# The mixer's first two weight tiles on the input ahead of its norm, and the next two tiles chunk by chunk

**Trace summary.** One profiled execution on the slowest core, in us unless ns is written; L12 is line 12 of the kernel. 1 busy time (PEld: TensorE's weight loads), 2 busy tenths in 40 slices (PEclk: granted clock), 3 DMA queues, 4 the chain that ended last, 5 costly groups with the idle time before them and its releaser, 6 DMA issues.

```text
span 2382.9 us, 49563 instructions
## 1 busy us (share of the span) xinstructions
PE 2316.4 (97%) x19159; PEld 2208.4 (93%) x19159; DVE 1039.5 (44%) x1894; ACT 744.6 (31%) x1113; POOL 952.3 (40%) x507
## 2 busy tenths in 40 slices
PE   7999999899998999999999999999999899999998
PEld 7999999889866999999999999998997589999998
DVE  5323324689363432332442332354965614233334
ACT  4222222532453422122342122144225425212223
POOL 3433434346504344344443343433762045344342
PEclk8999999999999999999999999999999999999999
DMA  4433323223687132232332332322338852233231
GB/s 131 121 92 103 104 80 102 54 63 99 217 266 234 54 105 80 78 106 78 98 88 80 103 98 82 97 65 63 81 92 277 264 163 81 71 97 96 71 97 55
DMA packets 333242, 261.38 MB, mean 110 GB/s; under 512 B 35126, under 2 KB 286768, under 8 KB 333104
## 3 DMA queue, kind: packets, MB, share of 16 engines
q1 hardware_dynamic: 330814, 254.60, 35.9%
q0 software_dynamic: 1920, 4.59, 0.5%
q10 hardware_dynamic: 386, 0.52, 0.1%
HBM read 250.86 MB, written 8.85 MB: 109 GB/s over the span
## 4 chain that ended last, share of the span: by engine, by line
PE 91%; POOL 2%; ACT 2%; DVE 2%; issue 1%; DMA 1%; SPq 1%; POOLq 0%; DVEq 0%; ACTq 0%
PE ps L1437 81%; PE ps L1733 2%; PE ps L1753 1%; PE ps L1834 1%; PE ps L1823 1%; PE ps L1815 1%; PE ps L1792 1%; SPq L476 1%; DMA vp<-in_cache_v 1%; PE ps L1597 1%; POOL w_lo L899 0%; DVE normed L1081 0%; PE ps L1610 0%; ACT h_hi L625 0%; DVE rms L1071 0%
## 5 line engine op out<-in xcount | busy, mean ns | idle before, releaser
L899 POOL TENSOR_TENSOR w_lo<-raw,w_hi 128x1024 fp32r<-128x1024 f32 (+1 forms) x336 | 811.7, 2429 | 1301.0 <-ACT w_hi L585 1296.3
L1437 PE MATMUL ps<-h_hi,w_hi 128*128 128x272 f32 x3904 | 801.9, 289 | 24.5 <-POOL w_lo L899 10.5
L1437 PE MATMUL ps<-h_lo,w_hi 128*128 128x272 f32 x3904 | 796.4, 288 | 0.8 <-DVE cat L1336 0.8
L1437 PE MATMUL ps<-h_hi,w_lo 128*128 128x272 f32 x3776 | 782.6, 289 | 0.0
L1437 PEld LDWEIGHTS ps<-h_hi,w_hi 128*128 128x128 f32 x3904 | 611.2, 189 | 33.8 <-issue 25.6
L1437 PEld LDWEIGHTS ps<-h_lo,w_hi 128*128 128x128 f32 x3904 | 611.0, 189 | 2.6 <-issue 1.8
L1437 PEld LDWEIGHTS ps<-h_hi,w_lo 128*128 128x128 f32 x3776 | 590.9, 189 | 0.0
L585 ACT ACTIVATE w_hi<-raw 128x1024 fp32r<-128x1024 f32 (+1 forms) x336 | 340.0, 1037 | 263.5 <-DMA raw<-in_ffn_gate 176.9
L1126 DVE SCALAR_TENSOR_TENSOR xT<-ps,xT 128x544 f32<-128x544 f32 x352 | 251.0, 723 | 175.8 <-PE ps L1437 174.9
L635 ACT ACTIVATE silu<-silu 128x544 f32<-128x544 f32 x88 | 58.0, 660 | 760.2 <-DVE silu L1114 760.2
L1437 PE MATMUL ps<-act_hi,w_lo 128*128 128x272 f32 x1408 | 291.5, 288 | 0.0
(11 more groups left out here) (240 smaller groups left out, 1583.6 us busy)
## 6 DMA issues: line engine op xcount, KB each, us to landing
raw<-in_ffn_gate SPq DMA_DIRECT2D x88, 512.0 KB, 3.8
raw<-in_ffn_up SPq DMA_DIRECT2D x88, 512.0 KB, 3.8
raw<-in_ffn_down SPq DMA_DIRECT2D x88, 512.0 KB, 3.6
kp<-in_cache_k SPq DMA_DIRECT2D x128, 256.0 KB, 3.9
vp<-in_cache_v SPq DMA_DIRECT2D x128, 256.0 KB, 4.9
raw<-in_w_in SPq DMA_DIRECT2D x48, 512.0 KB, 3.8
raw<-in_w_o SPq DMA_DIRECT2D x16, 512.0 KB, 6.5
kipages<-in_cache_kidx SPq DMA_DIRECT2D x128, 32.0 KB, 1.8
```

Of the source, the lines that this page charges most:

```text
L899: pool.tensor_tensor(w_lo[:, c % 6, 0:n], raw[:, c % 3, 0:n], w_hi[:, c % 6, 0:n].bitcast(F32), ALU.subtract).then_inc(units_split, 1)
L1437: ins = pe.matmul(out[:, hf, :], w, x[:, HT * hf:HT * (hf + 1)], start=first and w is w0 and x is xh, stop=last and w is w1)
```

**Starting point.**

- time, median of 3 runs (lowest to highest): 2382.47 us (2382.31 to 2383.11)
- profiled execution: its own time, its span: 2384.69 us, 2382.9 us
- busy share of the span: PE, DVE, ACT, POOL: 97%, 44%, 31%, 40%
- granted clock of TensorE, mean of the core: 0.991
- chain that ended last, by engine: PE 91%, POOL 2%, ACT 2%, DVE 2%, issue 1%, DMA 1%
- of it the tile matmuls (PE, L1437): 81%

**Reference program.**

```python
def _rmsnorm(x, g):
    xf = xf * lax.rsqrt(jnp.mean(xf * xf, axis=-1, keepdims=True) + EPS)
    return xf * g

def _index_scores(qi, wi, kidx):
    s = relu(einsum('bqhd,bsd->bqhs', qi, kidx) * IDX_DIM ** -0.5)
    return einsum('bqh,bqhs->bqs', wi * IDX_HEADS ** -0.5, s)

for l in range(DEPTH):                                  # xp: 512 prompt rows, xs: 32 sample rows
    x = x + 0.5 * _swiglu(_rmsnorm(x, norm_ffn1[l]), ...)
    z = _rmsnorm(x, norm_mix[l]) @ w_in[l]              # (544, 1024) @ (1024, 3144)
    bg, cg, xin, u, q, k, v, qi, ki, wi = split(z)      # conv, pooling, and attention over the top-k of the index
    x = x + concat([y_conv, y_pool, y_attn]) @ w_o[l]
    x = x + 0.5 * _swiglu(_rmsnorm(x, norm_ffn2[l]), ...)
```

**Change tried.** KI and WI now read a split of the mixer's input ahead of the norm: ScalarE and VectorE make it while the FFN's last tiles come in (`split_x`, `low_x`), and VectorE scales the two results by 1/rms. The sum of squares stands behind the fifth of their eight chunks. The normed input is split after that into the same buffers, each chunk once TensorE has used the old one. The state transposes and all four page transposes follow KI and WI and use other banks, and ScalarE empties them between its splits of the normed chunks. QI0 and QI1 then go chunk by chunk side by side, and the first index scores come one tile later than before. The parts of the diff that are left out number the semaphores.

```diff
@@ -116,9 +116,9 @@
            'CG0', 'XIN0', 'BG0', 'U0', 'Q0', 'Q1', 'Q2', 'Q3', 'K0', 'K1', 'K2', 'K3',
            'CG1', 'XIN1', 'BG1', 'U1', 'V0', 'V1', 'V2', 'V3']
 Z_NO = {n: i for i, n in enumerate(Z_TILES)}
-Z_PAIR = [2, 3, 0, 1, 0, 1] + [n % 4 for n in range(6, 26)]
+Z_PAIR = [0, 1, 0, 1, 0, 1] + [n % 4 for n in range(6, 26)]
 NT_BANK = (0, 2, 6, 4, 2)
-MIX = ['KIT0', 'KIT1', 'ST', 'KIT2', 'KIT3'] + Z_TILES[:3] + ['WA', 'QI1', 'IS0', 'IS1', 'IS2', 'QI2', 'IS3', 'IS4', 'IS5', 'QI3']
+MIX = Z_TILES[:2] + ['ST', 'KIT0', 'KIT1', 'KIT2', 'KIT3', 'WA', 'QI0', 'QI1', 'QI2', 'IS0', 'IS1', 'IS2', 'QI3', 'IS3', 'IS4', 'IS5']
 MIX += ['IS6', 'WT'] + [f'IS{n}' for n in range(7, 12)] + ['CG0', 'SC'] + Z_TILES[7:18] + ['TL0', 'KIN', 'PM0'] + Z_TILES[18:]
 MIX += ['TL1'] + [f'NT{n}' for n in range(5)]
...
@@ -384,6 +385,13 @@
         def norm_no(l, ph):
             return l * 3 + ph
+        def split_no(l, part):
+            return l * 4 + part
+        RAW, NORMED = 1, 2
+        FFN_SPLIT = {0: 0, 2: 3}
         def raw_loads(l, ph, i, c):
@@ -601,12 +609,6 @@
                         act.activation(normed[:, c // 2, :], xT[:, c, :], ACT.Copy, scale=gain(l, ph, c)).then_inc(gained, 1)
                     square(k, c)
-            def squares(k, xready):
-                for c in range(KC):
-                    act.wait_ge(x_updates, xready - (KC - 1 - c))
-                    square(k, c)
             def final_x(xready):
@@ -618,10 +620,14 @@
                 act.wait_ge(sum_mm, k + 1)
                 act.activation(halves(rms[:, :]), pair(p), ACT.Sqrt, scale=1.0 / D, bias=epsb[:, 0:1]).then_inc(root_done, 1)
-            def split_h(l, ph):
-                for c in range(KC):
+            def split_h(l, ph, chunks):
+                for c in chunks:
                     act.wait_ge(normed_done, l * KC + c + 1)
+                    if c < KC - 1:
+                        act.wait_ge(ki_chunk, l * (KC - 1) + c + 1)
+                    else:
+                        act.wait_ge(tiles, T(l, 'WI'))
                     act.activation(h_hi[:, c, :], normed[:, c % 4, :], ACT.Copy, scale=gain(l, ph, c)).then_inc(hhi_done, 1)
                     if c % 2:
@@ -690,29 +696,32 @@
             for l in range(DEPTH):
                 ffn(l, 0)
-                for c in range(3):
-                    hi(l, 1, 0, c, 512, slot_free=tile0(l, 0) + 12 * (FB - 2) + (7, 8, 16)[c])
-                squares(norm_no(l, 1), x0(l, 1))
+                for c in range(4):
+                    hi(l, 1, 0, c, 512, slot_free=tile0(l, 0) + 12 * (FB - 2) + (7, 8, 16, 16)[c])
+                split_x(l, 1, x0(l, 1))
+                hi(l, 1, 0, 4)
                 root(norm_no(l, 1), 2)
+                hi(l, 1, 0, 5)
                 def index_keys(r):
                     act.wait_ge(tiles, T(l, f'KIT{r}'))
                     if r == 3:
                         act.wait_ge(s_scr, 16 * DB)
-                    act.activation(kidxT[r][:, 0:PAST].rearrange("p (a b) -> p a b", a=2), pair(r % 2, P, 512), ACT.Copy).then_inc(kit_done, 1)
+                    act.activation(kidxT[r][:, 0:PAST].rearrange("p (a b) -> p a b", a=2), pair(2 + r % 2, P, 512), ACT.Copy).then_inc(kit_done, 1)
+                split_h(l, 1, range(5))
                 if l:
                     hold(act, "act", out_v[0], l * 48)
                     hold(act, "act", out_v[1], l * 32)
                 act.wait_ge(tiles, T(l, 'ST'))
                 act.activation(states[:, :, :], ps[:, 6:8, 0:136], ACT.Copy).then_inc(st_done, 1)
                 index_keys(0)
-                index_keys(1)
-                hi(l, 1, 0, 3, 512)
-                split_h(l, 1)
-                index_keys(2)
-                index_keys(3)
-                zdst = {'KI': ki[:, :], 'WI': wi[:, :]}
+                for r in range(1, 4):
+                    split_h(l, 1, (4 + r,))
+                    index_keys(r)
+                act.wait_ge(kiwi_done, 2 * (l + 1))
+                act.sem_inc(z_done, 2)
+                zdst = {}
                 zscale = {f'Q{c}': SCALE for c in range(4)}
                 for c in range(4):
@@ -760,13 +769,12 @@
                     act.wait_ge(score_mm, l * 2 + g + 1)
                     act.activation(srelu[:, g, :, :], ps[:, 0:3, 0:LT], ACT.Relu, scale=ID ** -0.5).then_inc(srelu_done, 1)
-                z_with_hi(0, 4)
+                z_with_hi(2, 5)
                 for n in range(3):
                     prompt_relu(n)
-                z_with_hi(4, 5)
+                z_with_hi(5, 6)
                 for n in range(3, 6):
                     prompt_relu(n)
-                z_with_hi(5, 6)
                 for n in range(6, 10):
                     prompt_relu(n)
@@ -898,19 +906,19 @@
                 hold(pool, "pool", units_hi, unit0(l, ph) + 6 * i + c + 1)
                 pool.tensor_tensor(w_lo[:, c % 6, 0:n], raw[:, c % 3, 0:n], w_hi[:, c % 6, 0:n].bitcast(F32), ALU.subtract).then_inc(units_split, 1)
-            def low_odd(l, ph):
-                k = norm_no(l, ph)
+            def low_odd(l, part):
+                k = split_no(l, part)
                 for c in range(1, KC, 2):
                     hold(pool, "pool", gained, (k - 1) * (KC // 2) + c // 2 + 1)
-                    slot = c % 4 if ph == 1 else c // 2
+                    slot = c % 4 if part == NORMED else c // 2
                     pool.tensor_tensor(h_lo[:, c, :], normed[:, slot, :], h_hi[:, c, :].bitcast(F32), ALU.subtract).then_inc(h_odd, 1)
             def ffn(l, ph):
                 for c in range(3):
                     lo(l, ph, 0, c)
                 if l or ph:
-                    low_odd(l, ph)
+                    low_odd(l, FFN_SPLIT[ph])
                 lo(l, ph, 0, 3)
                 with pool.Fori(0, FB - 1) as j:
@@ -990,10 +998,14 @@
                     pool.tensor_tensor(new(d[:, SEQ:TOK], DT), new(m[:, 15 + SEQ:NPX], 19)[:, :, 15:19], new(u[:, SEQ:TOK], DT), ALU.subtract).then_inc(d_done, 1)
                     hold(pool, "pool", d_done, l * 2 + j + 1)
-                for c in range(14):
-                    if c == 4:
-                        low_odd(l, 1)
-                    lo(l, 1, 0, c, 512 if c < 4 else 1024)
+                for c in range(4):
+                    lo(l, 1, 0, c, 512)
+                low_odd(l, RAW)
+                lo(l, 1, 0, 4)
+                lo(l, 1, 0, 5)
+                low_odd(l, NORMED)
+                for c in range(6, 14):
+                    lo(l, 1, 0, c)
                 conv_products(0)
@@ -1072,9 +1084,10 @@
             def norm(l):
-                k = norm_no(l, 1)
-                recip(k)
-                dve.wait_ge(rms_done, k + 1)
+                k = split_no(l, NORMED)
+                recip(norm_no(l, 1))
+                dve.wait_ge(rms_done, norm_no(l, 1) + 1)
+                dve.wait_ge(h_odd, k * (KC // 2))
                 for c in range(KC):
                     if c >= 4:
@@ -1083,10 +1096,14 @@
                         dve.wait_ge(hhi_done, k * KC + c)
                         dve.scalar_tensor_tensor(h_lo[:, c - 1, :], normed[:, (c - 1) % 4, :], gain(l, 1, c - 1), h_hi[:, c - 1, :].bitcast(F32),
                                                  ALU.mult, ALU.subtract).then_inc(h_ready, 1)
+                    if c in (1, 3):
+                        for n, dst in ((0, ki),) if c == 1 else ((1, wi),):
+                            dve.wait_ge(tiles, T(l, Z_TILES[n]))
+                            dve.tensor_tensor(halves(dst[:, :]), pair(Z_PAIR[n]), halves(rms[:, :]), ALU.mult).then_inc(kiwi_done, 1)
             def low_x(l, ph, c):
-                dve.wait_ge(hhi_done, norm_no(l, ph) * KC + c + 1)
+                dve.wait_ge(hhi_done, split_no(l, (0, RAW, 3)[ph]) * KC + c + 1)
                 dve.scalar_tensor_tensor(h_lo[:, c, :], xT[:, c, :], gain(l, ph, c), h_hi[:, c, :].bitcast(F32),
                                          ALU.mult, ALU.subtract).then_inc(h_ready, 1)
@@ -1140,7 +1157,7 @@
                 for c in range(KC):
                     add_chunk(FB - 1, t0 + T_FFN - 7, c)
-                    if nxt[1] == 0 and nxt[0] < DEPTH and c % 2:
+                    if nxt[0] < DEPTH and c % 2:
                         low_x(*nxt, c - 1)
                     if c >= 2:
...
@@ -1544,41 +1561,41 @@
                 def index_keys(r):
-                    if r < 2:
-                        pe.wait_ge(x_updates, x0(l, 1) - 3 + r)
+                    if r == 0:
+                        pe.wait_ge(root_done, norm_no(l, 1) + 1)
+                    elif r == 1:
+                        pe.wait_ge(st_done, l + 1)
                     else:
                         pe.wait_ge(kit_done, l * 4 + r - 1)
                     for pg in range(NPG):
-                        ins = pe.transpose(ps[:, 2 * (r % 2) + pg // 4, P * (pg % 4):P * (pg % 4) + P],
+                        ins = pe.transpose(ps[:, 4 + 2 * (r % 2) + pg // 4, P * (pg % 4):P * (pg % 4) + P],
```

(74 more changed lines are left out.)

**Forecast.** TensorE was taken to bound this stretch, waiting at the mixer's start for the norm's chain. Query tiles 3.7 us later, less perhaps 0.8 us from the scores, gave about 3 us a layer, 6 us in all: 2388.0 us, range 2377 to 2395 us.

**Effect.** The edit hardly moved the run time (+0.24%).

The changed kernel takes 2388.47 us (median of 12 runs), the kernel before 2382.64 us beside it (12 runs). The ratio is 1.0024, with a 95% interval of 1.0017 to 1.0032: slower by 5.8 us.

A forecast was written before the change was run, and what follows sets the result against it.

The forecast's parts named there:

- KI and WI follow the FFN without a wait: At the mixer's start: KI and WI follow the FFN at once, 12.3 us for 96 matmuls, TensorE working to about 436 us.
- The sum of squares is 5 to 6 us later, and the norm with it: VectorE's extra splits delay the last sum of squares to near 430.8 us; the reciprocal ends at 436 instead of 430.7 us.
- The transposes can't start before 445.3 us and end near 452 us: Three page transposes of 2.0 us each wait for ScalarE's five normed splits and state copy; some clock lost after idling.
- The query tiles end 3.7 us later: Behind the page transposes, two query tiles taking 12.3 us together end, with the small transposes, near 464.5 us, 3.7 us later.
- The scores placed later save 0.8 us: Index scores placed later save perhaps 0.8 us of waits behind the query copies.
- 3 us a layer, 6 us in all: Total claimed for the change: about 3 us more in each layer, 6 us in all; chance of slower 0.50.
- The other side, 2375 us, if ScalarE and VectorE kept TensorE busy: Fast normed chunks keep TensorE busy from the FFN's end; query tiles end near 457.5 us; chance of faster 0.24.

**Why the change was slower, as predicted, and where the sum of terms was off.**

**The main cause of the outcome.** The change makes TensorE stand still for 6.6 us in each layer, because ScalarE copies the states (rows that TensorE has transposed) out of their banks only behind its split of the fifth normed chunk, and all but the first group of page transposes wait for that copy; the 24 transposes then run at a granted clock of 0.50 (until after 448 us) and take 5.32 instead of 3.3 us. All of TensorE's waits there grew from 6.0 us before the change to 8.4 us. This is shown: with ScalarE's copy of the states moved behind the first split and its copies of the pages spread between the later ones, and nothing else changed, the kernel took 2374.09 us, 9.8 us less than the kernel before beside it; the changed kernel took 2388.47 us, 5.8 us more. The split of the unnormed input, the paired tiles and the later norm were all still there. So the idea of the change pays; its order on ScalarE gave back more than it brought.

Times below that are counted from the first update start where VectorE adds the FFN's last result to the first chunk (411.86 us with the change, 412.38 us before).

**KI and WI follow the FFN without a wait.** Right: their first 60 matmuls took 7.80 us without a break, and before them TensorE waited 0.23 us.

**The sum of squares is 5 to 6 us later, and the norm with it.** The size was right (5.6 us, counted from the first update), the reason only in part. The prediction put it down to VectorE's extra low parts. With those cut from 544 to 8 columns the sum ended as late as ever, 18.3 us behind the first update. What sets it is a loop of the two engines: VectorE updates a chunk, ScalarE copies it for the split (twice for every second chunk) and only then squares it, and VectorE adds the square, for every second chunk at 1.54 us beside GpSimd's low part instead of 0.72 us, before it updates the next one. Two chunks take 4.2 us in this way. With the squares taken first the reciprocal started 2.2 us earlier, but VectorE's first normed chunk then ran beside a GpSimd weight split and took 2.84 us, and the time did not fall. With the squares first and the low parts cut as well, the reciprocal started another 1.5 us earlier, and the kernel took 2384.45 us, 0.8 us more than the kernel before. So VectorE's low parts count once ScalarE's order is out of the way.

**The transposes can't start before 445.3 us and end near 452 us.** The step was right, its length too long. They started at 444.2 us and ended at 449.6 us. The row read as one group of 2.0 us was of 16 matmuls, two groups; a group takes 1.0 to 1.1 us at full clock. The clock's loss made three groups 5.3 us, not 3.3 us.

**The query tiles end 3.7 us later.** Mis-sized, in part for the same reason: counted from the first update they ended 1.9 us later.

**The scores placed later save 0.8 us.** This step failed: by the traces they cost. From the query tiles' end to CG0, the tile behind most index scores, the changed kernel needs 1.2 us more than the kernel before. VectorE now has eight products of scores to add in one go (5.40 us), and TensorE waits 0.8 us for it. With the scores alone put back the way from the query tiles to CG0 was 0.6 us shorter, the whole from the first update to CG0 0.4 us in layer 0 and 1.0 us in layer 1, and the kernel took 2387.15 us, 3.3 us more than the kernel before. Where the other 0.6 us went was not tried.

**3 us a layer, 6 us in all.** Measured on the traces, from the first update to CG0: 3.1 and 2.85 us, and 5.8 us in time. The mechanism was right, ScalarE's order that keeps the transposes waiting; that the sum met the time so closely was luck, for two terms were off in opposite directions: 1.9 instead of 3.7 us up to the query tiles, and 1.2 us lost instead of 0.8 us saved behind them.

**The other side, 2375 us, if ScalarE and VectorE kept TensorE busy.** The run with the states copied early is that case, at 2374.09 us. Its price was near, again by two misses: the query tiles ended 5.3 us earlier than in the kernel before, not 3.3 us, and 1.4 us were lost behind them. What it hung on was named too loosely: neither engine had to be faster, only the copies to come earlier.

Left open: how much of the gain stays if the scores are put back too; that was not tried. And which of ScalarE's two split copies weighs more in the loop.

**What to carry to other kernels.**

When work is moved to fill a wait, look at what the waiting engine does next and at which place in another engine's in-order program its release stands: here a 0.4 us copy stood behind five splits that depended on the chain that had just been made longer. Copies that free banks for the engine that bounds the kernel go ahead of work that must wait anyway. An engine in a loop with another may gain nothing from less work of its own: here VectorE's cut low parts brought nothing until ScalarE squared first. Find the step of the loop that it waits for.

**What the runs showed of the hardware.**

- A pair of VectorE's products of two SBUF operands (128 by 544, fp32) took 1.36 us where GpSimd was idle, with the change. With the squares first it took 3.44 us: its first one ran beside GpSimd's weight splits and took 2.84 us (433.07 to 435.9 us, where ScalarE's split of its result starts) and ended 0.6 us behind GpSimd's (435.3 us), so it seems to have waited for it. The additions of squares show the same: 0.72 us alone, 1.54 us beside GpSimd's low part, from 428.64 to 430.18 us, where GpSimd's ended at 429.60 us. The Trainium skill, page "SBUF — State Buffer", section "Who interferes with whom", says that a VectorE instruction with two SBUF inputs contends with a GpSimd instruction that reads SBUF, and that the port pair they share is an exclusive lock; the trace agrees, with 2.84 us for the first of the pair.
- After 6.6 us of idle time TensorE's granted clock was 0.50 (1.2 GHz of 2.4 GHz) from 444.2 to 448 us, and 1.00 again from 450 us. With ScalarE's copy of the states moved ahead, two waits of 1.1 and 0.5 us stood in its place, and the granted clock stayed at 1.00. Of the 7.0 us that the earlier copy of the states brought in layer 0, 2.05 us were the clock's.
